# State-space scan: both directions' decay factors ahead of the weight tile on ScalarE, their products a step later on VectorE

**Trace summary.** How to read it: one execution, slowest core, us unless ns; L and a number is a source line. 1 busy time by engine, 2 the same in 40 slices (tenths; PEclk the granted TensorE clock), 3 DMA queues, 4 the chain that set the end, 5 groups by cost and what they waited for, 6 DMA issues and landing times.

```text
span 1251.3 us, 17140 instructions
## 1 busy us (share of the span) xinstructions
PE 1191.4 (95%) x6392; PEld 940.9 (75%) x6392; DVE 826.8 (66%) x1205; ACT 572.0 (46%) x982; POOL 85.5 (7%) x73
## 2 busy tenths in 40 slices
PE   5999899898987999999999999999999899999998
PEld 3567677676766787787887887886887568988997
DVE  3663697897967563785585684785665985745655
ACT  3531374736557423632331421424744674744543
POOL 0000102010020024000000000044000003000000
PEclk9999999999999999999999999999999999999999
DMA  9667243241421234354544543542243004455554
GB/s 359 251 254 281 84 123 113 72 131 51 144 76 60 84 101 156 135 185 135 181 159 146 195 140 134 202 150 67 96 141 117 17 2 135 148 180 190 188 186 151
DMA packets 46684, 179.02 MB, mean 143 GB/s; under 512 B 5088, under 2 KB 7456, under 8 KB 43552
## 3 DMA queue, kind: packets, MB, share of 16 engines
q1 hardware_dynamic: 46336, 177.66, 41.1%
q10 hardware_dynamic: 288, 0.56, 0.1%
HBM read 177.05 MB, written 1.15 MB: 142 GB/s over the span
## 4 chain that ended last, share of the span: by engine, by line
PE 72%; DVE 16%; ACT 6%; issue 3%; DMA 2%; DVEq 0%; SPq 0%; ACTq 0%
PE ps L1709 48%; PE ps L1716 8%; PE ps L1971 6%; DVE cacc L1408 4%; PE ps L1799 1%; ACT ey L1121 1%; PE ps L1732 1%; DVE sm L1657 1%; DVE ey L1484 1%; ACT u L1019 1%; DVE mixF L1510 1%; DVE xbc L1421 1%; DVE w_lo L1258 1%; DVE ycomb L1495 1%; DVE prob L1682 1%
## 5 line engine op out<-in xcount | busy, mean ns | idle before, releaser
L967 ACT ACTIVATE w_hi<-raw 128x1024 fp32r<-128x1024 f32 x206 | 216.7, 1052 | 243.3 <-DMA raw<-in_w_ff 179.4
L1258 DVE TENSOR_TENSOR w_lo<-raw,w_hi 128x1024 fp32r<-128x1024 f32 x206 | 256.8, 1247 | 98.2 <-ACT w_hi L967 98.0
L1709 PE MATMUL ps<-a_hi,w_hi 128*128 128x512 f32 (+1 forms) x868 | 318.4, 367 | 0.4 <-DVE w_lo L1258 0.4
L1709 PE MATMUL ps<-a_hi,w_lo 128*128 128x512 f32 (+1 forms) x868 | 307.6, 354 | 0.0
L1709 PE MATMUL ps<-a_lo,w_hi 128*128 128x512 f32 (+1 forms) x868 | 307.4, 354 | 0.0
L1709 PEld LDWEIGHTS ps<-a_hi,w_hi 128*128 128x128 f32 x868 | 164.1, 189 | 27.5 <-issue 2.6
L1709 PEld LDWEIGHTS ps<-a_lo,w_hi 128*128 128x128 f32 x868 | 164.2, 189 | 25.0 <-issue 1.0
L1709 PEld LDWEIGHTS ps<-a_hi,w_lo 128*128 128x128 f32 x868 | 164.0, 189 | 23.2
L1709 PE MATMUL ps<-b_hi,w_hi 128*128 128x512 f32 x304 | 119.2, 392 | 0.0
L1709 PE MATMUL ps<-b_lo,w_hi 128*128 128x512 f32 x304 | 118.4, 390 | 0.0
L1709 PE MATMUL ps<-b_hi,w_lo 128*128 128x512 f32 x304 | 118.3, 389 | 0.0
(11 more groups left out here) (257 smaller groups left out, 1656.5 us busy)
## 6 DMA issues: line engine op xcount, KB each, us to landing
raw<-in_w_ff SPq DMA_DIRECT2D x128, 512.0 KB, 3.4
mring<-in_w_mod SPq DMA_DIRECT2D x24, 1024.0 KB, 6.9
mring<-in_w_mod SPq DMA_DIRECT2D x32, 768.0 KB, 5.0
raw<-in_w_in_even SPq DMA_DIRECT2D x36, 512.0 KB, 5.7
ey<-acum_rows SPq DMA_DIRECT2D x32, 384.0 KB, 4.8
raw<-in_w_in_odd SPq DMA_DIRECT2D x18, 512.0 KB, 3.5
raw<-in_w_out_even SPq DMA_DIRECT2D x16, 512.0 KB, 3.4
raw<-in_w_out_odd SPq DMA_DIRECT2D x8, 512.0 KB, 3.8
```

The lines of the kernel that those rows point to most:

```text
L967: nc.scalar.activation(w_hi[:, u % RING, :, :], raw[:, u % RING, :, :], ACT.Copy).then_inc(hi_done, 1)
L1258: v.tensor_tensor(w_lo[:, u % RING, :, :], raw[:, u % RING, :, :], w_hi[:, u % RING, :, :].bitcast(F32), ALU.subtract).then_inc(lo_done, 1)
L1709: ins = mm(out_ap, w_[:, n % RING, k, :], (x_[k][:, 0:ntok] if type(x_) is list else x_[:, k, 0:ntok]), start=(k == 0 and j == 0), stop=(k ...
```

**Starting point.**

| what | value |
|---|---|
| median of three runs | 1251.89 us |
| profiled execution | 1253.19 us, span 1251.3 us |
| granted TensorE clock, mean | 0.998 |
| TensorE (PE) busy | 1191.4 us, 95% |
| VectorE (DVE) busy | 826.8 us, 66% |
| ScalarE (ACT) busy | 572.0 us, 46% |
| `w_hi` tile on ScalarE, L967 | 1052 ns each |
| `w_lo` tile on VectorE, L1258 | 1247 ns each |

**Computes.**

```python
seg = a_cum[:, :, :, None] - a_cum[:, :, None, :]
decay = jnp.exp(jnp.where(lower[:, :, None, None], seg, NEG_INF))
cb = jnp.einsum("bclgn,bcsgn->bclsg", cc, bc)
y_diag = jnp.einsum("bclsgr,bcsgrp->bclgrp", cb[..., None] * decay, xdt)
states = jnp.einsum("bcsgn,bcsgrp->bcgrpn", bc, xdt * decay_to_end[..., None])
h_last, h_enter = lax.scan(carry_state, h0, ...)
y_off = jnp.einsum("bclgn,bcgrpn->bclgrp", cc, h_enter) * jnp.exp(a_cum)[..., None]
```

**Change tried.** In `script()`, both directions' `seg` steps of a chunk stand one after the other, ahead of the weight product's slot. VectorE's multiplication is no longer part of `seg`: it is a step `gmul` of its own, behind the slot. At a group's head `gmul` of the forward direction stands right after the first slot, and that of the backward direction where the backward `seg` stood.

```diff
         if g == 0:
             s += [("toks", g, c_) for c_ in ch]
             s.append(("cb", g))
-        s.append(("seg", g, "f", ch[0]))
+        s += [("seg", g, d, ch[0]) for d in "fb"]
         slot(0)
+        s.append(("gmul", g, "f", ch[0]))
         if g:
             s.append(("ysum", g - 1))
         states(0, 3)
-        s.append(("seg", g, "b", ch[0]))
+        s.append(("gmul", g, "b", ch[0]))
         states(3, 3)
         mixsplits(0, 0)
         slot(1)
...
         for n in range(NCH):
             if n < NCH - 1:
-                s.append(("seg", g, "f", ch[n + 1]))
+                s += [("seg", g, d, ch[n + 1]) for d in "fb"]
             mixsplits(0, *((), (4,), (6, 7), ())[n])
             if n:
                 s.append(("yt", g, ch[n - 1]))
             s.append(("yoff", g, ch[n]))
             slot(2 + n)
             if n < NCH - 1:
-                s.append(("seg", g, "b", ch[n + 1]))
+                s += [("gmul", g, d, ch[n + 1]) for d in "fb"]
             mixsplits(0, *((), (5,), (), ())[n])
             s.append(("y", g, ch[n]))
...
-                elif k == "seg":
-                    di = dirs[st[2]]
-                    dve.wait_ge(seg_done, seg_n[st] + 1)
+                elif k == "gmul":
+                    n, di = seg_n[("seg",) + st[1:]], dirs[st[2]]
+                    dve.wait_ge(seg_done, n + 1)
                     dve.wait_ge(*latest())
-                    ey = decay_tile(seg_n[st] // 2)
+                    ey = decay_tile(n // 2)
                     v.tensor_tensor(ey[:, di, :, :], ey[:, di, :, :], cbm[:, st[3], di, None, :].broadcast_to([P, R, P]), ALU.mult).then_inc(signal(g_done), 1)
```

**Predicted.** In the scan VectorE and TensorE were taken to pace each other, with ScalarE between them at group heads. Group losses of 0.5 + 0.3 + 0.3 + 1.9 = 3.0 us gave 1254.9 us, range 1250.5 to 1257.5.

**After the run.** The edit cost 0.95% of the run time.

The changed kernel took 1264.06 us, the median of four runs (1263.49 to 1266.17), against 1251.99 us of the kernel before in the same call: 1.0095 times the time before, 95% interval 1.0079 to 1.0111. The profiled execution took 1263.49 us, with a span of 1261.7 us and a mean granted TensorE clock of 0.992 (before 0.998).

The account below looks back on a forecast made before the run.

Parts of the forecast that it names:

- The sign: Whole kernel: slower by over 0.2% given 0.46, within 0.2% 0.38, faster by over 0.2% 0.16.
- The step at a group's head: Head of each group: hent copies 3.5 us later, VectorE's 3.36 us wait gone, VectorE at about 224.8 us as before.
- The step that failed first: Behind the heads: TensorE about 3.3 us behind, shrinking in idle times of 0.7 to 1.6 us to 0.3 in groups 1, 2.
- the sum: Scan losses of group 0, groups 1 and 2 and the last group: 0.5 + 0.3 + 0.3 + 1.9 = 3.0 us.
- Group 0 was put at 0.5 us: Group 0 of the scan: 0.5 us of TensorE's lag left after its idle times.
- The last group was put at 1.9 us: Last group, ScalarE nearly without a gap: the a_hi tile and what follows some 2 us late, 1.9 in the sum.
- The chain: Last group: TensorE 2.5 us late, so zt too; with both directions ahead, the a_hi tile comes some 2 us late.
- The rival that the waits would really disappear: Scan: VectorE's decay-factor waits go, groups close about 1.2 us sooner in each of four, 1247 us; faster by over 0.2%: 0.16.

**Why the prediction was wrong.**

The main cause of the 12 us: at the head of each head group VectorE's low weight part (`w_lo`) stands ahead of its copies of the states (`hent`), as it did before, and now ahead of its first multiplication too, while ScalarE makes the tile that it needs (`w_hi`) only after both directions' decay factors. VectorE stood in one wait of 7.75 us ahead of the copies, and TensorE waited 4.29 us for them instead of 0.61. With that one operation of VectorE moved behind the first three states, and nothing else, the kernel took 0.9989 times the time before (0.9972 to 1.0005) instead of 1.0095.

**The sign was right, the size was not.** The forecast was 1254.9 us, 3 us slower, in a range of 1250.5 to 1257.5; it took 1264.06 us.

**The step at a group's head held.** The prediction said that VectorE's wait of 3.36 us for the backward factors would go, that the copies would come 3.5 us later and that VectorE would stand where it stood before. Against the group's mark (the Square with which ScalarE closes the group before) the copies came 3.7 us later, and VectorE's second multiplication, behind which its remaining head work stands, 0.3 us later. Its waits there were 4.18 + 3.36 us before and 7.75 us after.

**The step that failed first: TensorE's lag would be 3.3 us and would shrink in its idle times, leaving 0.3 us in each of groups 1 and 2.** The lag was 4.4 us where TensorE hands its work on (ScalarE began to empty the bank of the second weight product, `cpad`, 19.8 us behind the mark instead of 15.4), and groups 1 and 2 took 75.70 and 77.03 us instead of 74.13 and 74.14. The idle time that was to absorb the lag stood behind this hand-over: before the change TensorE's wait of 1.63 us ended at 228.57 us, and the bank was emptied from 227.04 us on.

Two things were left out of the sum. One is the pair of directions behind the late product: ScalarE empties the bank, makes both directions' factors of the next chunk and only then the tanh of the convolution, which VectorE needs. VectorE, which had waited for no tanh, waited 1.63 and 2.96 us in groups 1 and 2, and these groups less that wait took 74.07 us each: the tanh wait is their whole loss. With the pairs of chunks 2 to 4 taken apart and the heads left as changed, VectorE waited for no tanh and groups 1 and 2 lost only 0.3 and 0.5 us. With the heads put back and the pairs left, they lost nothing. It takes both.

The other is the granted clock: TensorE waited 4.29 us, and then worked in part at half clock (0.75 over 226 to 230 us in group 1, 0.50 over 301 to 305 us in group 2). With the wait filled by a repeated product, so that the clock stayed at 1.00 while VectorE waited the same 7.75 us, the bank was still emptied 3.6 us late, VectorE waited 0.77 us for the tanh, and groups 1 and 2 took 74.87 and 74.84 us against 76.14 and 75.93 in the changed kernel beside it. So even at full clock they lost 0.7 us each, not 0.3. By the Trainium skill, page "TensorE: Matmul & The Clock Gate", section "What's actually happening", the engine's clock is gated by how busy it has lately been, with 1.2 and 2.4 GHz as its two levels. The traces agree, with drops after the changed kernel's waits of 4.3 to 5.1 us and none in groups 1 and 2 where 1.06 us was left of the wait.

**Group 0 was put at 0.5 us and lost 2.46.** With the heads put back alone it still lost 1.20 us: there VectorE comes to the tanh 3.7 us after ScalarE begins to empty the bank, two directions (5.3 us) with the tanh don't fit in, and it waited 2.67 us. With the heads alone changed it lost 1.61 us.

**The last group was put at 1.9 us and lost 4.10.** The chain was the one forecast: a late `zt` (a `z` product that ScalarE empties), then ScalarE without a gap, then late `a_hi` tiles. But the `zt` of the second product came 4.6 us late against the group's mark, and that of the third, by which the prediction reckoned, 4.5 us late, where 2.5 was assumed, since they hang on the same lag. The `a_hi` tile was 4.5 us late, where some 2 were forecast. With the heads as before this group lost 0.7 us.

**The rival that the waits would really disappear, for 1247 us**, did not hold for this kernel, but it names a gain that is there. With `w_lo` behind the first three states, groups 1 and 2 took 70.91 and 70.82 us, 3.2 and 3.3 us less than before. That is nearly VectorE's second wait of 3.36 us. In the changed kernel the second wait went too, and the longer first wait took all of it. With `w_lo` moved, group 0 and the last group were still 1.15 and 1.99 us longer than before, so the whole came out even with the kernel before and not faster.

Open is how the last group divides. It lost 5.6 us in the one profile with the heads as changed and the pairs put back, more than with both changed (4.1 us in one profile, 6.1 us in the second, where it took 68.35 us and the half clock lasted longer). A run in which the `z` product's `gate` also stands behind the copies was not made.

**What to carry to other kernels.**

An operation that waits for another engine holds up everything behind it on its own engine, so when a producer is made later, look at what stands behind its consumer, and move the consumer back with it. Two waits of an engine that are merged into one cost much the same on that engine (7.54 and 7.75 us here), but not on those that it feeds: what lay between the two waits is now behind both. And a lag that is said to be absorbed must be followed to each hand-over, here TensorE to ScalarE to VectorE, and not only set against the lagging engine's own idle time. The Trainium skill, page "Perfetto Trace Analysis", section "Tensor Engine Instruction (MATMUL, LD_WEIGHTS)", calls ScalarE and VectorE strict FIFO; the trace agrees for VectorE: TensorE had ended the products that the two copies read by 220.71 us, and the copies started at 224.29 us, behind a `w_lo` that waited until 222.11 us and the multiplication after it.

**What the runs showed of the hardware.**

- A wait of TensorE of 4.3 us inside a busy stretch was followed by half clock in each group where it stood (the granted clock was 0.82 and 0.75 in two stretches of 4 us in group 1, and 0.50 over 225 to 227 us), and this cost 1.1 to 1.3 us of the time of groups 1 and 2 beyond the wait. With the pairs taken apart it cost them less, as they lost 0.3 and 0.5 us in all with a like drop. Work that no one needs, put into the wait, took the drop away and shortened those groups.
- How long the half clock lasts differs between profiles of one kernel: the changed kernel's group 2 took 77.03 us in one, with 0.50 over all of 301 to 305 us, and 75.93 us in another, with 0.66 over 302 to 306 us. Where it sets in differs too: in group 1 it fell at the end of the wait in the first (0.57 over 224.5 to 225 us, TensorE back at 224.99), and in the second it was still 1.00 over 222 to 226 us, with TensorE back at 225.28 us. The last group took 66.32 and 68.35 us.
- With the products of the sum of squares made twice, TensorE waited about 2.3 us at the heads of groups 1 and 2. The granted clock was 0.87 over 223 to 227 us in group 1 and stayed at 1.00 in group 2: equal waits, and a drop after only one of them.
